# Which queue asks for the activations' stores: SyncE's or ScalarE's

## The chip, the cores and the metric

The kernel runs on one core of one Trainium2 chip. The metric is the device time of one execution in microseconds (us), the median over several runs. The core has five engines that each work through their own instructions in order: TensorE (PE, matmuls; its weight loads are shown as PEld), VectorE (DVE), ScalarE (ACT), GpSimd (POOL) and SyncE (SP). They meet only at semaphores. SP, ACT and POOL can ask for DMA transfers; the profile shows them as queues of their own (q1 for SP, q10 for ACT, q0 for POOL), all carried by the same 16 DMA engines.

## The reference

Two sequences of 512 tokens (a prompt and a sample, width 1024, float32) go through one encoder layer each: layer norm; a projection; a Fourier mix and a windowed attention, gated and merged; a second norm; and then a "PEER" expert layer, a gated embedding term and a last norm. The expert layer is the part that matters here:

```
s1, i1 = top_k(scores_1, 16); s2, i2 = top_k(scores_2, 16)   # 8 heads, 128 keys per side
fs, fi = top_k(all 16 x 16 sums, 16)                          # 16 of 16384 experts for a head
gate = softmax(fs)
act  = gelu(x . u[expert])            # u: 16384 x 1024
out  = sum over heads and choices of gate * act * v[expert]   # v: 16384 x 1024
```

## The kernel before, in words

All 16384 rows of `u` are multiplied densely with all 512 tokens of a sequence. Every float32 operand is split into a large and a small part, so one product takes three matmuls (`three`, L1295). The 16384 experts form 128 tiles (`EXPERT_TILES`) of 128 experts; one tile is 24 matmuls of 128x512 into one PSUM bank (two banks take turns).

The order is: layer of the prompt (s = 0); **first pass** of the prompt over 128 tiles of `u`; layer of the sample (s = 1); first pass of the sample; and then one **second pass** over 128 tiles of `v` for the sample. The prompt has no dense second pass: its 512 chosen rows of `v` per token row are gathered by POOL (`fetch_rows`, L853) and added by DVE (`add_rows`, L939) all through the sample's work, and its chosen activations are gathered by POOL from DRAM (`fetch_value`, L843).

A tile n of a first pass is made so:

- SP loads `u_t[n]` into one of four slots of `u_raw` (`load_u`, L387; `DEEP` = 4, 512 KB a tile).
- ACT rounds it into `w_hi` (`split_u`, L688; two slots). In the prompt's pass POOL subtracts to make `u_lo` (L815, four slots), and SP stores it (`lo_dram`, L460). In the sample's pass SP loads `u_lo` back instead (L494).
- PE multiplies (L1566 or L1596), and counts `w_used`.
- ACT applies the gelu from PSUM into `act_t[:, n % 4, :]` (`gelu`, L713). Before it writes a slot it waits on `act_stored[n % 4]`: the store of tile n - 4 must have landed in DRAM.
- SP waits for that gelu and stores the 128x512 slot (256 KB) to `act_dram[s, n]` (`store_act`, L390). This wait stands in SP's order behind the loads for later tiles, and ahead of those of the next tile.

ACT's order in both first passes is `split_u(n + 1)`, `gelu(n)`, and then what else the tile has. So `split_u(n + 2)` comes right after `gelu(n)`. PE waits at tile n for `w_hi` and `u_lo` of n, and for the gelu of n - 2 (its bank).

In the sample's pass the tiles 55 to 118 carry more: DVE spreads the chosen gates into one-hot tiles, PE multiplies 8 small matmuls a tile (L1602), ACT copies them (`gates_out`, L740), and every fourth tile SP stores a piece of 2 MB (`g_dram`, L501; 16 pieces). At n = 121 (`FIRST_LOADS_AT`) ACT itself waits until all pieces have landed, and then asks on its own queue for the first two groups of gates for the second pass:

```
if n == FIRST_LOADS_AT:
    act.wait_ge(g_stored, 16 * PIECES)
    for group in range(2):
        act.dma_start(g_in[group][:], g_dram[...]).then_inc(g_back[group], 16)
```

Each group is 2 MB, in runs of 1 KB. In tiles 124 to 127 SP already asks for `v` and for `act_in` of the second pass (L496, L504). After the prompt's pass SP asks for the first three weight pairs of the sample's layer (`load_pair`, L366, called at L472, L474 and L478), 1 MB each; pair 0 needs the stores of `u_lo` of tiles 124 and 125 to have landed and tile 125 to be multiplied, pair 1 needs tile 127.

In the second pass ACT rounds `v` (`split_v`), DVE makes `ga`, `v_lo` and `a_lo` (L1266, L1269, L1271), and PE does 24 matmuls a tile into all eight banks.

Of the kernel before, what the change touches and what calls it, by code (L numbers as in the profile page):

```python
# [70 lines left out]
DEEP = 4  # L71
# [81 lines left out]
def encoder(nc, x, p_t, weights, u_t, v_rows, keys_t, sink, emb_g, emb_b, ln1_g, ln1_b, ln2_g, ln2_b,  # L153
            identity, key_iota, group_dft, token_dft, attn_bias, out):
    ln_params = [(emb_g, emb_b), (ln1_g, ln1_b), (ln2_g, ln2_b)]
    with ExitStack() as ctx:
# [199 lines left out]
        def _(sp):  # L356
# [30 lines left out]
            def load_u(n):  # L387
                sp.dma_start(u_raw[:, n % DEEP, :], u_t[n]).then_inc(u_in[n % DEEP], 16)

            def store_act(s, n):  # L390
                sp.wait_ge(act_made, 2 + s * EXPERT_TILES + n + 1)
                sp.dma_start(act_dram[s, n], act_t[:, n % DEEP, :]).then_inc(act_stored[n % DEEP], 16)

            def load_act(n):
                slot = n % DEEP
                sp.wait_ge(act_stored[slot], 16 + deep_landed(EXPERT_TILES + n, slot))
# [15 lines left out]
            for s in range(SEQS):  # L412
                base, mu = s * STREAM, s * STREAM + LAYER_TILES
                if s == 0:
                    for tt in range(NT):
                        sp.dma_start(resid0[:, tt, :], x[0, cols_of(tt), :]).then_inc(x_in[tt], 16)
                        if tt == 0:
                            load_ln(0)
                    load_layer(s, 0, 8)
                else:  # L420
                    load_layer(s, PAIRS, 8)
                    sp.wait_ge(w_lo_made[1], made(base - 1))
                    sp.wait_ge(row_i_made, NT)
                    for slot in range(DEEP):
                        sp.wait_ge(act_stored[slot], 16 + 16 // DEEP * EXPERT_TILES)
                sp.dma_start(gdft[:], group_dft).then_inc(mix_in, 16)
                sp.dma_start(bias[:], attn_bias).then_inc(mix_in, 16)
                load_layer(s, 8, MERGE_AT)
                sp.dma_start(dft[:], token_dft.rearrange("c (t p) n -> p c t n", p=P)).then_inc(dft_in, 16)
                load_ln(3 if s else 1)  # L430
                load_layer(s, MERGE_AT, MERGE_AT + 6)
                if s:
                    sp.wait_ge(m_lo_made, 2 + KD + 1)
                    for tt in range(NT):
                        sp.dma_start(resid1[:, tt, :], start_dram[tt]).then_inc(start_in, 16)
                load_layer(s, MERGE_AT + 6, QUERY_AT + 2)
                sp.wait_ge(w_used, made(base + QUERY_AT - 1))
                sp.wait_ge(m_lo_made, 2 + KD * (s + 1))
                sp.dma_start(keys[:], keys_t).then_inc(keys_in, 16)
                sp.dma_start(pt_raw[:], p_t[s]).then_inc(pt_in, 16)  # L440
                load_layer(s, QUERY_AT + 2, LAYER_TILES)
                for slot in range(DEEP):
                    load_u(slot)
                if s == 0:
                    for j in (LAYER_TILES - 2, LAYER_TILES - 1):
                        sp.wait_ge(w_lo_made[1], made(j))
                        keep_w(j)
                    sp.wait_ge(ple_added, 2)
                    for tt in range(NT):
                        sp.dma_start(resid_dram[tt], resid0[:, tt, :]).then_inc(resid_stored, 16)  # L450
                    for tt in range(NT):
                        sp.dma_start(early[:, tt, :], x[1, cols_of(tt), :]).then_inc(x_in[tt], 16)
                    load_ln(2)
                    for n in range(EXPERT_TILES):
                        sp.wait_ge(w_lo_made[0], made(mu + n))
                        sp.wait_ge(w_lo_made[1], made(mu + n))
                        if n + DEEP < EXPERT_TILES:
                            load_u(n + DEEP)
                        if reloaded(n):
                            sp.dma_start(lo_dram[n], u_lo[n % DEEP][:].bitcast(F32)).then_inc(u_lo_stored[n % DEEP], 16)  # L460
                        store_act(s, n)
                        if n == EXPERT_TILES - 16:
                            sp.wait_ge(ln_done, NT * 3)
                            for tt in range(NT):
                                sp.dma_start(start_dram[tt], early[:, tt, :]).then_inc(start_stored, 16)
                    for k in range(2):
                        if kept_before(EXPERT_TILES + k):
                            sp.wait_ge(u_lo_stored[k], 16 * kept_before(EXPERT_TILES + k))
                    sp.wait_ge(w_used, made(mu + EXPERT_TILES - DEEP + 1))
                    for slot in range(2):  # L470
                        sp.wait_ge(w_kept[slot], 16 + 32 * len(range(slot, LAYER_TILES, 2)))
                    load_pair(0)  # L472
                    sp.wait_ge(w_used, made(mu + EXPERT_TILES - 1))
                    load_pair(1)  # L474
                    for k in range(2, DEEP):
                        if kept_before(EXPERT_TILES + k):
                            sp.wait_ge(u_lo_stored[k], 16 * kept_before(EXPERT_TILES + k))
                    load_pair(2)  # L478
                    sp.wait_ge(start_stored, 16 * NT)
                else:  # L480
                    for k in range(DEEP):
                        sp.wait_ge(w_used, made(mu - 3 if k < 2 else mu - 1))
                        if reloaded(k):
                            sp.dma_start(u_lo[k][:].bitcast(F32), lo_dram[k]).then_inc(u_lo_back[k], 16)
                    load_ln(LN2_LOAD)
                    for n in range(EXPERT_TILES):
                        sp.wait_ge(w_hi_made, STREAM + n + 1)
                        if not reloaded(n):
                            sp.wait_ge(w_lo_made[1], 2 + STREAM + made_upto(n))
                        if n + DEEP < EXPERT_TILES:  # L490
                            load_u(n + DEEP)
                        if n + DEEP in RELOADED:
                            sp.wait_ge(w_used, made(mu + n))
                            sp.dma_start(u_lo[n % DEEP][:].bitcast(F32), lo_dram[n + DEEP]).then_inc(u_lo_back[n % DEEP], 16)  # L494
                        if n + DEEP >= EXPERT_TILES:
                            load_v(n + DEEP - EXPERT_TILES)  # L496
                        done, left = divmod(n - GATES_AT, PIECE_BATCHES)
                        if left == 0 and 0 < done <= PIECES:
                            piece = done - 1
                            sp.wait_ge(g_copied, 4 + 2 * PIECE_BATCHES * done)  # L500
                            sp.dma_start(g_dram[piece], g_tile[:, piece % 2]).then_inc(g_stored, 16)  # L501
                        store_act(s, n)
                        if n >= EXPERT_TILES - DEEP:
                            load_act(n - EXPERT_TILES + DEEP)  # L504
                    for n in range(EXPERT_TILES - DEEP):
                        sp.wait_ge(v_lo_made, n + 1)
                        load_v(n + DEEP)
                        sp.wait_ge(ga_made, n + 1)
                        load_act(n + DEEP)
                        if n % G_GROUP == G_GROUP - 1 and n // G_GROUP + 2 < EXPERT_TILES // G_GROUP:  # L510
                            load_g(n // G_GROUP + 2)
                    for tt in range(NT):
                        sp.wait_ge(ln_done, NT * 5 + tt + 1)
                        sp.dma_start(out[1, cols_of(tt), :], resid1[:, tt, :]).then_inc(stored, 16)
# [3 lines left out]
        def _(act):  # L518
# [43 lines left out]
            for s in range(SEQS):  # L562
# [150 lines left out]
                def gelu(n):  # L713
                    slot = n % DEEP
                    act.wait_ge(w_used, made(mu + n))
                    act.wait_ge(act_stored[slot], deep_landed(e0 + n, slot))
                    act.activation(act_t[:, slot, :], ps[:, n % 2, :], ACT.Gelu).then_inc(act_made, 1)  # L717

                def gate_exps(tt):
                    act.wait_ge(gate_x_made, NT * s + tt + 1)  # L720
# [2 lines left out]
                if s == 0:  # L723
                    for n in range(EXPERT_TILES):
# [5 lines left out]
                        if n == NORM_AT:  # L730
                            for tt in range(NT):
                                deviation(2, tt)
                    continue

                def chosen_out(tt):
# [29 lines left out]
                for n in range(EXPERT_TILES):  # L765
# [22 lines left out]
                    if 0 <= batch < GATE_BATCHES:  # L788
                        gates_out(batch)
                        if rows_at_batch(batch) >= HK * (prompt_norms + 1):  # L790
                            deviation(4, prompt_norms)
                            prompt_norms += 1

                for n in range(EXPERT_TILES):
                    if n:
                        split_v(n)
                    if rows_at(n) >= HK * (prompt_norms + 1):
                        deviation(4, prompt_norms)
                        prompt_norms += 1
# [915 lines left out]
```

## Time and profile before

| what | value |
|---|---|
| median of 3 runs | 3379.34 us (3376.19 to 3380.81) |
| profiled execution, device time | 3365.84 us |
| its span, first to last instruction | 3364.0 us |
| granted TensorE clock, mean | 0.982 |
| PE busy | 3211.4 us, 95% |
| ACT busy | 1027.3 us, 31% |
| DMA queues: SP's q1, POOL's q0, ACT's q10 | 708.80 MB, 272.96 MB, 4.19 MB |

The span is cut by the kernel's order: the prompt's first pass runs from about 551 to 1253 us, the sample's from about 1800 to 2638 us, the second pass after that. Busy shares are averages; the waits of each stretch, and the order of instructions inside it, say what sets the time there. A wait marked "issue" is one for which the profile shows no releaser. For a DMA the timeline shows the time in which the asking engine was held by it, not the transfer.

### The profile page before, as it was taken

Reading aid. Unit: us, or ns where it says so; the run is one execution under the profiler, and the core shown is the slowest. Engines: PE = TensorE matmul, PEld = TensorE weight load, DVE = VectorE, ACT = ScalarE, POOL = GpSimd, SP = SyncE. Lnnn points to the kernel's source line nnn. Section 1 sums busy time; section 2 is a strip of 40 time slices with the busy share of each in tenths; the row PEclk is TensorE's granted clock in tenths of the full one; section 3 lists DMA queues with packets and bytes.
Section 4 is the critical chain, followed back from the end, with each engine's and each line's share of the span. In section 5 each row is a group of like instructions: output and inputs, shape, how many; then the busy total and the mean of one; then the engine's idle time right before and its main releaser. Section 6 shows DMA issues by size and latency. Waiting matters only on the chain.

```text
span 3364.0 us, 40491 instructions
## 1 busy us (share of the span) xinstructions
PE 3211.4 (95%) x14740; PEld 2635.9 (78%) x14740; DVE 1965.2 (58%) x3363; ACT 1027.3 (31%) x1427; POOL 1852.8 (55%) x1430
## 2 busy tenths in 40 slices
PE   6999899999999998899999999999997999999998
PEld 5677687888888877478878888888886877887786
DVE  3521315995100000855648997888885677887788
ACT  2432222333322221410102333444453222332222
POOL 3034334655544432676474332776776788888871
PEclk9999899999999999999999999999998999999999
DMA  6268678777777875599689998999999999999995
GB/s 237 98 210 275 217 240 303 244 238 243 241 244 239 251 244 214 155 353 345 255 326 354 310 325 292 372 392 394 393 394 408 361 334 328 347 359 341 344 346 181
DMA packets 322538, 988.38 MB, mean 294 GB/s; under 512 B 46896, under 2 KB 80176, under 8 KB 310960
## 3 DMA queue, kind: packets, MB, share of 16 engines
q1 hardware_dynamic: 226960, 708.80, 60.2%
q0 software_dynamic: 91264, 272.96, 22.4%
q10 hardware_dynamic: 4128, 4.19, 0.4%
q8 instruction: 110, 1.80, 0.2%
q14 instruction: 76, 0.62, 0.1%
HBM read 737.28 MB, written 248.51 MB: 293 GB/s over the span
## 4 chain that ended last, share of the span: by engine, by line
PE 50%; POOL 20%; issue 20%; DVE 6%; DMA 3%; another core or an unknown queue 1%; DVEq 1%; SPq 0%; ACT 0%; POOLq 0%; ACTq 0%
PE ps L1297 15%; PE ps L1299 15%; PE ps L1298 15%; POOL value L849 7%; POOL v_row L866 7%; POOL w_lo L815 4%; PE ps L1602 3%; DVE acc L954 2%; POOL u_lo L815 1%; DMA v_row<-in_v_rows,row_i 1%; DMA pair<-pair_dram 1%; DMA pair_dram<-w_lo 0%; DMA act_in<-act_dram 0%; DMA lo_dram<-u_lo 0%
## 5 line engine op out<-in xcount | busy, mean ns | idle before, releaser
L1297 PE MATMUL ps<-xt_hi,w_hi 128*128 128x512 f32 (+1 forms) x2424 | 989.4, 408 | 31.2 <-issue 19.3
L866 POOL DMA_INDIRECT v_row<-in_v_rows,row_i x512 | 663.4, 1296 | 510.6 <-DVE acc L954 389.1
L1298 PE MATMUL ps<-xt_lo,w_hi 128*128 128x512 f32 (+1 forms) x2424 | 941.1, 388 | 0.0
L954 DVE SCALAR_TENSOR_TENSOR acc<-v_row,share,acc 128x1024 f32<-128x1024 f32 x512 | 657.9, 1285 | 299.3 <-DMA v_row<-in_v_rows,row_i 225.0
L1299 PE MATMUL ps<-xt_hi,u_lo 128*128 128x512 f32 x2048 | 801.5, 391 | 0.0
L849 POOL DMA_INDIRECT value<-act_dram,value_i x512 | 643.7, 1257 | 229.0 <-issue 155.7
L815 POOL TENSOR_TENSOR u_lo<-u_raw,w_hi 128x512 fp32r<-128x512 f32 x256 | 360.0, 1429 | 344.9 <-ACT w_hi L698 337.9
L1297 PEld LDWEIGHTS ps<-xt_hi,w_hi 128*128 128x128 f32 x2424 | 460.5, 190 | 110.0 <-issue 22.0
L1298 PEld LDWEIGHTS ps<-xt_lo,w_hi 128*128 128x128 f32 x2424 | 460.5, 190 | 71.4 <-issue 0.2
L1299 PEld LDWEIGHTS ps<-xt_hi,u_lo 128*128 128x128 f32 x2048 | 385.5, 188 | 82.1
L717 ACT ACTIVATE act_t<-ps 128x512 f32<-128x512 f32 x256 | 153.1, 598 | 968.9 <-PE ps L1299 874.8
L1297 PE MATMUL ps<-w_hi,a_hi 128*128 128x512 f32 x1008 | 395.4, 392 | 15.4 <-DVE a_lo L1271 15.3
L1299 PE MATMUL ps<-w_hi,a_lo 128*128 128x512 f32 x1008 | 393.7, 391 | 0.0
L1298 PE MATMUL ps<-u_lo,a_hi 128*128 128x512 f32 x1008 | 393.7, 391 | 0.0
L815 POOL TENSOR_TENSOR w_lo<-w_raw,w_hi 128x512 fp32r<-128x512 f32 x138 | 180.9, 1332 | 360.1 <-ACT w_hi L534 360.1
L698 ACT ACTIVATE w_hi<-u_raw 128x1024 fp32r<-128x1024 f32 x256 | 272.3, 1063 | 62.4 <-PE ps L1299 25.4
L920 DVE TENSOR_TENSOR xt_lo<-ps,xt_hi 128x512 fp32r<-128x512 f32 x32 | 20.3, 681 | 406.3 <-ACT xt_hi L544 406.3
L760 ACT ACTIVATE w_hi<-u_raw 128x1024 fp32r<-128x1024 f32 x126 | 133.6, 1060 | 372.6 <-PE ps L1299 368.3
L1297 PEld LDWEIGHTS ps<-w_hi,a_hi 128*128 128x128 f32 x1008 | 190.2, 189 | 60.4 <-DVE u_lo L1269 17.4
L1602 PEld LDWEIGHTS ps<-hot_row,hot_col 128*128 128x128 f32 x1024 | 192.2, 188 | 44.6
L1299 PEld LDWEIGHTS ps<-w_hi,a_lo 128*128 128x128 f32 x1008 | 190.1, 189 | 40.1
L1298 PEld LDWEIGHTS ps<-u_lo,a_hi 128*128 128x128 f32 x1008 | 190.4, 189 | 38.9
(220 smaller groups left out, 4117.5 us busy)
## 6 DMA issues: line engine op xcount, KB each, us to landing
u_raw<-in_u_t SPq DMA_DIRECT2D x256, 512.0 KB
pair<-pair_dram SPq DMA_DIRECT2D x69, 1024.0 KB
lo_dram<-u_lo SPq DMA_DIRECT2D x128, 512.0 KB, 5.3
act_dram<-act_t SPq DMA_DIRECT2D x256, 256.0 KB
u_lo<-lo_dram SPq DMA_DIRECT2D x128, 512.0 KB
u_raw<-in_v_rows SPq DMA_DIRECT2D x128, 512.0 KB
w_raw<-in_weights SPq DMA_DIRECT2D x69, 512.0 KB, 5.1
pair_dram<-w_hi SPq DMA_DIRECT2D x69, 512.0 KB, 5.7
```

The costliest lines, as they stand in the source:

```text
L698: act.activation(w_hi[:, (mu + n) % 2, :], u_raw[:, slot, :], ACT.Copy).then_inc(w_hi_made, 1)
L717: act.activation(act_t[:, slot, :], ps[:, n % 2, :], ACT.Gelu).then_inc(act_made, 1)
L760: act.activation(v_hi, u_raw[:, n % DEEP, :], ACT.Copy).then_inc(v_hi_made, 1)
L815: pool.tensor_tensor(lo[:, here], raw[:, here], hi[:, here].bitcast(F32), ALU.subtract).then_inc(w_lo_made[half], 1)
L849: pool.indirect_dma_start(out=value[:, tt, k:k + 1], out_offset=None, in_=values, in_offset=bass.IndirectOffsetOnAxis(ap=value_i[:, tt, k: ...
L866: pool.indirect_dma_start(out=v_row[:, i % ROWS_DEEP, :], out_offset=None, in_=v_rows, in_offset=bass.IndirectOffsetOnAxis(ap=row_i[:, tt, ...
L920: dve.tensor_tensor(xt_lo[there], ps[:, n % 4, :].rearrange("p (k t) -> p k t", k=4), xt_hi[there].bitcast(F32), ALU.subtract).then_inc(xt ...
L954: dve.scalar_tensor_tensor(out=there, in0=v_row[:, i % ROWS_DEEP, :], scalar=share[:, tt, k:k + 1], in1=there, op0=ALU.mult, op1=ALU.add). ...
L1297: pe.matmul(where, lh, rh, start=first, stop=False)
L1298: pe.matmul(where, lh, rl, start=False, stop=False)
L1299: return pe.matmul(where, ll, rh, start=False, stop=last)
L1602: mm = pe.matmul(ps[:, 4 + 2 * (batch % 2) + k // 4, cols_of(k % 4)], hot_col[:, batch % 2, k, :], hot_row[:, batch % 2, k, :], start=True ...
```

## The change

The store of an activation tile is no longer asked for by SP. ACT asks for it on its own queue, one tile later: after `gelu(n)` it asks for the store of tile n - 1. The last tile's store follows after the loop of the prompt's pass, and ahead of the second pass for the sample's. SP's `store_act` goes, and with it SP's wait for the gelu in each tile.

```diff
-            def store_act(s, n):
-                sp.wait_ge(act_made, 2 + s * EXPERT_TILES + n + 1)
-                sp.dma_start(act_dram[s, n], act_t[:, n % DEEP, :]).then_inc(act_stored[n % DEEP], 16)
...
                         if reloaded(n):
                             sp.dma_start(lo_dram[n], u_lo[n % DEEP][:].bitcast(F32)).then_inc(u_lo_stored[n % DEEP], 16)
-                        store_act(s, n)
...
                             sp.dma_start(g_dram[piece], g_tile[:, piece % 2]).then_inc(g_stored, 16)
-                        store_act(s, n)
                         if n >= EXPERT_TILES - DEEP:
                             load_act(n - EXPERT_TILES + DEEP)
...
                     act.wait_ge(act_stored[slot], deep_landed(e0 + n, slot))
                     act.activation(act_t[:, slot, :], ps[:, n % 2, :], ACT.Gelu).then_inc(act_made, 1)
+                    if n:
+                        store_act(n - 1)
+
+                def store_act(n):
+                    act.wait_ge(act_made, 2 + e0 + n + 1)
+                    act.dma_start(act_dram[s, n], act_t[:, n % DEEP, :]).then_inc(act_stored[n % DEEP], 16)
...
+                    store_act(EXPERT_TILES - 1)
                     continue
...
+                store_act(EXPERT_TILES - 1)
                 for n in range(EXPERT_TILES):
                     if n:
                         split_v(n)
```

## Rows read from the trace of the kernel before

**Rows 1.** The page, part 1: busy us, share of the span, instructions of each engine.
```profile
PE 3211.4 (95%) x14740; PEld 2635.9 (78%) x14740; DVE 1965.2 (58%) x3363; ACT 1027.3 (31%) x1427; POOL 1852.8 (55%) x1430
```

**Rows 2.** PE's waits (total, times, longest us) in 540:700, 1240:1330, 2560:2640, 2640:2800.
```profile
PE ps L1297 <- POOL u_lo L815: 2.0, 3, 1.6
...
PE ps L1297 <- DMA pair<-pair_dram: 2.9, 1, 2.9
...
PE ps L1297 <- issue: 19.3, 1, 19.3
...
PE ps L1297 <- DVE a_lo L1271: 3.1, 4, 1.3
```

**Rows 3.** Timeline of one tile, prompt's pass: start, us, engine, line, operation, idle before.
```profile
801.62 0.60 ACT L717 ACTIVATE act_t<-ps 128x512 f32<-128x512 f32 x1 [3.89 <-PE ps L1299]
...
802.11 1.05 ACT L698 ACTIVATE w_hi<-u_raw 128x1024 fp32r<-128x1024 f32 x1
...
802.25 0.32 SPq L392 DMA_DIRECT2D act_dram<-act_t  x1
...
802.66 0.38 SPq L388 DMA_DIRECT2D u_raw<-in_u_t  x1
...
803.25 2.54 POOL L815 TENSOR_TENSOR u_lo<-u_raw,w_hi 128x512 fp32r<-128x512 f32 x2 [2.90 <-ACT w_hi L698]
...
807.06 0.60 ACT L717 ACTIVATE act_t<-ps 128x512 f32<-128x512 f32 x1 [3.89 <-PE ps L1299]
```

**Rows 4.** The stores at L392: ns to ask for one, min/median/max, first and last start.
```profile
L392 SPq DMA_DIRECT2D act_dram<-act_t x256: 319/320/1692, 565.3 to 2633.3; - x128
```

**Rows 5.** Timeline of POOL, 540:620: the slowest pair of subtractions.
```profile
606.44 5.84 POOL L815 TENSOR_TENSOR u_lo<-u_raw,w_hi 128x512 fp32r<-128x512 f32 x2 [0.75 <-ACT w_hi L698]
```

**Rows 6.** Timelines of POOL, SP and PE at the end of the prompt's pass.
```profile
1243.88 2.54 POOL L815 TENSOR_TENSOR u_lo<-u_raw,w_hi 128x512 fp32r<-128x512 f32 x2 [2.90 <-ACT w_hi L698]
...
1253.76 0.32 SPq L392 DMA_DIRECT2D act_dram<-act_t  x1
...
1260.04 0.55 PE L1297 MATMUL ps<-xt_hi,pair 128*128 128x256 f32 x1 [2.93 <-DMA pair<-pair_dram]
```

**Rows 7.** Chain that ended last, same place: start, us, what.
```profile
1254.26 5.65 DMA pair<-pair_dram
```

**Rows 8.** The page, part 6: DMA issues, KB each, median us from issue to landing.
```profile
lo_dram<-u_lo SPq DMA_DIRECT2D x128, 512.0 KB, 5.3
```

**Rows 9.** Timeline of ACT, 2540:2640: gelus of tiles 121, 122, 123 and 125, and L775.
```profile
2578.57 0.60 ACT L717 ACTIVATE act_t<-ps 128x512 f32<-128x512 f32 x1 [3.89 <-PE ps L1299]
2583.40 18.57 ACTq L775 DMA_DIRECT2D g_in<-g_dram  x2
...
2603.04 0.58 ACT L717 ACTIVATE act_t<-ps 128x512 f32<-128x512 f32 x1
...
2610.91 0.60 ACT L717 ACTIVATE act_t<-ps 128x512 f32<-128x512 f32 x1 [6.34 <-issue]
...
2621.79 0.60 ACT L717 ACTIVATE act_t<-ps 128x512 f32<-128x512 f32 x1 [3.89 <-PE ps L1299]
```

**Rows 10.** Busy time by stretch; after POOL: granted clock, DMA share, GB/s.
```profile
2584.00:2590.00 6.00, 0.00 (x0) 0.00 (x0) 2.57 (x2) 0.00 (x0) 2.28 (x2) 0.74 1.04 408
```

**Rows 11.** The two requests at L775: ns to ask, min/median/max.
```profile
L775 ACTq DMA_DIRECT2D g_in<-g_dram x2: 392/9264/18137, 2583.4 to 2583.8; - x2
```

**Rows 12.** The page, part 3: ACT's queue over the span: packets, MB, share of 16 engines.
```profile
q10 hardware_dynamic: 4128, 4.19, 0.4%
```

**Rows 13.** DMA queues in 2583:2603 (two rows), 2603:2625, 2634:2638.
```profile
q1 hardware_dynamic: 1103, 3.44, 43.7%
q10 hardware_dynamic: 954, 0.98, 14.0%
...
q10 hardware_dynamic: 2316, 2.36, 32.6%
...
q10 hardware_dynamic: 115, 0.11, 7.8%
```

## The prediction, made before the change was run

> **What bounds the kernel now.** I read the page's busy times first: TensorE is busy for 3211 of 3364 us and ScalarE for 31% [rows 1], so an edit counts only where it opens or closes one of TensorE's few gaps. TensorE's waits, asked stretch by stretch, list those gaps [rows 2]. In the two first passes, which the change touches, there are four places: 2.0 us at the start of the prompt's pass (POOL's `u_lo` late), 2.9 us at its end (the sample's first weight pair not landed), 19.3 us late in the sample's pass, and none in all the tiles between. Behind the sample's pass the second pass has 3.1 us of small waits on DVE. Then I read the timeline of one tile for the slack on ScalarE's path, and the timelines and queue tables around the two larger gaps.
>
> The 19.3 us gap is the one to understand. ScalarE ends the gelu of tile 121, waits until the gates' pieces have landed, asks at 2583.40 for two 2 MB loads, and is held for 18.57 us [rows 9]; the first request took 0.39 us and the second 18.14 [rows 11]. The queue table says why: in 2583 to 2603 ScalarE's queue moved 954 packets of 1 KB and SyncE's 1103 of about 3 KB [rows 13], nearly the same number, as if the DMA engines took a packet from each queue in turn. Of the 4096 packets asked for (4.19 MB in all, [rows 12]) some 3100 were still queued when the second request came back. So my reading is that a queue holds about 3100 outstanding packets and the second request waited for room. The rest drained slowly: 2316 packets in 2603 to 2625, and the last ones in 2634 to 2638 [rows 13]; both groups had landed at about 2636.
>
> **Steady tiles: one more request on ScalarE.** One tile is 5.44 us (807.06 - 801.62, [rows 3]). The request lands between gelu(n) and split_u(n + 2). On SyncE it holds for 0.32 us by the median and 1.69 at most [rows 4]; ScalarE's is taken as the same, from 0 (it may overlap the gelu that is still running) to 1.69. The wait in it, for gelu(n - 1), is over since a tile. What is late if it isn't hidden: `w_hi`, then POOL's subtraction, then TensorE's tile n + 2. POOL starts at 803.25 and each half takes 1.27, so the first half is there at 804.5 and is used when the next tile starts at about 807.0: slack 2.5 us. So 256 x 0.32 = 82 us of requests lie beside matmuls and cost 0. Where DVE's work slows POOL, a pair takes up to 5.84 us [rows 5]; first half ready at 609.4, second at 612.3, wanted at about 610.3 and 613.0: slack still 0.7 to 0.9, more than 0.32. Behind the request nothing else of ScalarE's is urgent. In the gates' tiles it has more work, but at 31% busy over the span also room. I take 0, bounds 0 and +2 (a handful of tiles where 1.69 meets a slack of 0.7).
>
> **Steady tiles: SyncE loses its wait.** Today the load of u for the next tile follows the store (802.25, then 802.66, [rows 3]), so it is asked for when the gelu is done. Afterwards it goes when `u_lo` is made, some 2 us sooner. TensorE waits for neither in the middle of the passes [rows 2], so the gain is 0. At the start of the prompt's pass, where it does (2.0 us), the queue is full: the store of tile 0 stood behind u of tile 4, and on its own queue shares the DMA engines with it. 256 KB at the 408 GB/s of [rows 10] are 0.6 us. I take +0.6, bounds -2.0 (the whole gap) and +1.3 (two stores).
>
> **The end of the prompt's pass.** SyncE asks for pair 0 only after the last store, that is after the last gelu: store at 1253.76, pair 0 at 1254.26, 5.65 us to land, and TensorE idles 2.93 us before 1260.04 [rows 6, 7]. Without the store SyncE is held by the last `u_lo` (POOL ends at 1246.42) and by landings of `u_lo` stores, 5.3 us each by the median [rows 8], of tiles 124 and 125, asked for a tile or more earlier. So pair 0 goes out near 1247 and is there near 1253, before TensorE is ready at 1257.1. Gap gone: **-2.9**. Next in line is pair 1, which waits for tile 127 (about 1252.9) and lands near 1259, wanted a tile later: in time. Bounds -2.9 and 0.
>
> **Tiles 119 to 123: the long request.** The stores leave SyncE's queue, so three of them (those asked for between the last gates' piece and the request, 3 x 256 KB) now go beside the piece and not behind it: the piece lands up to 786 KB / 408 GB/s = 1.9 us later. Against that, SyncE's backlog during the request is three stores (384 packets) shorter. With 1103 - 384 = 719 packets at the turn-taking rate of 1103 / 20 = 55 a us it lasts 13 us, in which ScalarE's queue drains as many; the other 235 of its 954 go at 105 a us or more (2316 / 22, [rows 13]) in 2 us. The request holds for some 15.3 us instead of 18.5. Together -1.3; I take -0.7, bounds -4 and +2.
>
> **Tiles 121 to 125: a store behind 4 MB.** This is the term that decides. The store of tile 121 is now asked for by ScalarE after gelu(122), that is right after the long request, on the same queue. gelu(125) may not write its slot until that store has landed, and today it starts at 2621.79 [rows 9]. If packets of one queue go in order, the store lands only after both 2 MB loads. Today they are through at 2636. In the new kernel SyncE's queue is lighter in 2603 to 2625 by the stores, and what it asks for after tile 127's `w_hi` isn't asked for while ScalarE waits. So the 4096 - 954 - 2316 = 826 packets left at 2625 go at about 130 a us (between the 105 seen and what one queue alone could do) in 6.4 us: about 2631, less the 0.7 above; the store's own 256 KB (0.6 us) and its landing (1 us) give gelu(125) at about 2632. Behind it on ScalarE stand split_u(127), gelu(126) and all of the second pass. TensorE's tile 127 would start at 2621.8 + 5.4 = 2627.2; now `w_hi` for it is there at 2632 + 0.5 + 1.05 = 2633.6 (both steps as in [rows 3]). Stall 6.4 us. The clock adds to it: in the stretch after TensorE stopped at 2584 the granted clock was 0.74 by the mean [rows 10], which is 2.9 of 6 us at the full and the rest at the lower level (2.4 and 1.2 GHz), and the first tile after the stop took 2610.91 - 2603.2 = 7.7 us instead of 5.44 [rows 9, 3]. [...] Term: **+8.6**. Bounds: 0, if the queue drains all of its 3100 packets at 150 a us (landed by 2625); +14.3, if the loads are through at 2636 as today (gelu at 2637.7, stall 12.1, clock 2.2).
>
> The Trainium skill, "DMA: Bandwidth & Descriptors", section "Queues, rings and completion order", says that each DMA engine goes round the queue rows with work, a packet at a time, and consumes the descriptors of one ring in order. By that rule the term above stands, and the equal packet counts of the trace agree. The same page's "Issuing engines are not separate DMA queues" says that asking from several engines saves only the sequencer's issue time; taken alone it would leave the small terms and no stall. No row shows a 256 KB store behind a long load on one queue.
>
> **The sum.** 0 + 0.6 - 2.9 - 0.7 + 8.6 = +5.6. On the profiled execution, 3365.84 (span 3364.0 and 1.84 around it), that is 3371.4. That execution lies 13.5 us under the median of the runs shown, so on the median: 3379.34 + 5.6 = 3385 us.
>
> **Rivals.** *The store lands in time* (0.15): the queue drains fast enough after 2603, or packets don't queue in order. For it speaks that SyncE asks for less then; against it, 2316 packets in 22 us. Then -3.0: 3376. *The other side, faster* (0.10): the 19.3 us gap itself shrinks, because the backlog that the long request fights is 384 packets shorter, and the gates' piece isn't later. Price -4.0 (its lower bound), with pair 0's -2.9 and the start's gap closed in part, -1: 3371.5. It decides only if the store of tile 121 lands before about 2625.6, since otherwise tile 127 takes it back. *More comes back than is gained* (0.20): the loads end no sooner than today, and the request finds the queue full and holds ScalarE: +14.3 - 3.5 + 1 to +3: 3391 to 3395. *The change has no visible effect* (0.05): terms cancel or the gap at 1260 is only moved to the layer's next wait: 3379.
>
> **How the numbers follow.** The forecast's own case has 0.50, at +2 to +10. What can be told from no change here is 0.2%, 6.8 us. Slower by more: nearly half of the forecast's case (0.22), and nearly all of the larger stall (0.18): 0.40. Faster by more: 0.08 of the faster rival and a little of the one above it: 0.11. Within: 0.49. Eight times in ten it should lie from -4.3 to +16.7: 3375 to 3396.
>
> **What would show it.** On ScalarE's timeline, the gelu of tile 125 with an idle time of about 14 us instead of 3.89, and TensorE idle for about 6 us before tile 127, a granted clock under 1 after it. In the queue table, q10 with 71 MB. SyncE's first pair asked for near 1247 and no gap before the sample's first tile. L775 held for 15 to 19 us. ScalarE's requests at about 0.32 us each, and no new waits of TensorE on POOL between 620 and 1240. I am wrong if gelu(125) starts on time (then 3376 or less), or if TensorE waits in the steady tiles.

## The result, and the profile after

Over 15 runs of each, the changed kernel takes 3389.75 us (median; 3372.89 to 3409.96), the one before 3378.87 us (3368.85 to 3396.38). The ratio is 1.0034, 95% interval 1.002 to 1.0048: slower by 11.5 us (7 to 16). Predicted were 3385 us and +5.6 us, in a range of 3375 to 3396.

The profiled execution has a span of 3399.1 us, 35 us over that of before. That is far more than the medians differ, so I don't read the whole span as the change's; which part is scatter comes below.

The page of the changed kernel shows that the stores did move. Part 3, queue: packets, MB, share of 16 engines (before: [rows 12]):

```profile
q1 hardware_dynamic: 190096, 641.67, 53.8%
q0 software_dynamic: 91264, 272.96, 22.3%
q10 hardware_dynamic: 40992, 71.32, 5.5%
```

ScalarE's timeline around the long request, from tile 121's gelu to tile 125's (before: [rows 9]; the request of the groups is now at L776, a store's at L717):

```profile
2603.16 0.60 ACT L711 ACTIVATE act_t<-ps 128x512 f32<-128x512 f32 x1 [3.89 <-PE ps L1301]
2603.16 0.34 ACTq L717 DMA_DIRECT2D act_dram<-act_t  x1
2605.88 17.42 ACTq L776 DMA_DIRECT2D g_in<-g_dram  x2
2623.41 1.06 ACT L692 ACTIVATE w_hi<-u_raw 128x1024 fp32r<-128x1024 f32 x1 [19.65 <-issue]
2623.52 16.40 ACTq L717 DMA_DIRECT2D act_dram<-act_t  x1
2624.37 0.58 ACT L711 ACTIVATE act_t<-ps 128x512 f32<-128x512 f32 x1
2640.02 1.06 ACT L692 ACTIVATE w_hi<-u_raw 128x1024 fp32r<-128x1024 f32 x1 [15.07 <-issue]
2640.13 1.20 ACTq L717 DMA_DIRECT2D act_dram<-act_t  x1
...
2649.57 0.60 ACT L711 ACTIVATE act_t<-ps 128x512 f32<-128x512 f32 x1 [7.06 <-issue]
...
2659.33 0.60 ACT L711 ACTIVATE act_t<-ps 128x512 f32<-128x512 f32 x1 [8.21 <-DMA act_dram<-act_t]
```

The store of tile 121 is asked for at 2623.52, and its request alone holds ScalarE for 16.40 us. (In the program it comes after gelu(122), which starts at 2624.37: the request waits only for gelu(121), and starts ahead of the compute instruction before it.) Behind the request in ScalarE's order stands `split_u(124)` (2640.02), and TensorE's tile 124 needs what it makes. gelu(125) then waits 8.21 us for that store to land. TensorE's gaps in the same stretch, and two at the prompt's pass (before: [rows 2, 6]):

```profile
575.53 0.77 PE L1299 MATMUL ps<-xt_hi,w_hi 128*128 128x512 f32 x1 [4.82 <-POOL u_lo L817]
...
1256.90 0.38 PE L1299 MATMUL ps<-xt_hi,pair 128*128 128x256 f32 x1 [0.54 <-DVE xt_lo L922]
...
2624.56 0.77 PE L1299 MATMUL ps<-xt_hi,w_hi 128*128 128x512 f32 x1 [16.01 <-issue]
2641.17 0.76 PE L1299 MATMUL ps<-xt_hi,w_hi 128*128 128x512 f32 x1 [8.44 <-issue]
2660.97 0.47 PE L1299 MATMUL ps<-xt_hi,w_hi 128*128 128x512 f32 x1 [0.56 <-issue]
```

The matmuls of 0.77 us instead of 0.39 or 0.47 stand at the lower clock: the granted clock is 0.50 (1.2 GHz) in 575 to 578 and again in 2641 to 2646.5. So the second stop, of 8.44 us, cost a second slow tile: gelu(124) comes 8.4 us after tile 124's start (2649.57 - 2641.17) where a tile is 5.44.

A measure of the tail that leaves the scatter out is the time from the last gate copy to the last gelu. The tiles' rows of the kernel before and then of the changed one (line, ns, first to last start):

```profile
L748 ACT ACTIVATE g_tile<-ps x128: 1091/1149/1210, 2100.5 to 2563.4; 128x512 f32<-128x512 f32 x128
L717 ACT ACTIVATE act_t<-ps x256: 578/598/602, 558.9 to 2632.7; 128x512 f32<-128x512 f32 x128
```

```profile
L749 ACT ACTIVATE g_tile<-ps x128: 1040/1154/1232, 2122.7 to 2587.9; 128x512 f32<-128x512 f32 x128
L711 ACT ACTIVATE act_t<-ps x256: 577/598/602, 554.4 to 2666.7; 128x512 f32<-128x512 f32 x128
L717 ACTq DMA_DIRECT2D act_dram<-act_t x256: 325/327/16396, 559.9 to 2667.4; - x128
```

Before 2632.7 - 2563.4 = 69.3 us, changed 2666.7 - 2587.9 = 78.8: +9.5. (A wait just behind the last gelu, at the start of the second pass, isn't in this measure; where one is long, it is named beside it.) The last row also gives the price of an undisturbed request on ScalarE: 0.33 us by the median. No wait of TensorE between 700 and 1240 us is listed in either kernel, so those there, one a tile, cost nothing.

### The profile page after: what moved, and what is told of

The parts are those of the page before. It is cut to its first block, busy times and chain, and to the rows that moved or that the text cites. A ratio compares the mean times of both kernels' runs of the same rounds, so it can differ in the third digit from the quotient of the medians.

```text
span 3399.1 us, 40491 instructions
## 1 busy us (share of the span) xinstructions
PE 3219.8 (95%) x14740; PEld 2639.7 (78%) x14740; DVE 1965.5 (58%) x3363; ACT 1028.1 (30%) x1427; POOL 1837.4 (54%) x1430
## 4 chain that ended last, share of the span: by engine, by line
PE 57%; issue 17%; POOL 17%; DVE 3%; DMA 3%; another core or an unknown queue 2%; DVEq 1%; ACT 0%; SPq 0%; POOLq 0%; ACTq 0%
PE ps L1299 18%; PE ps L1301 17%; PE ps L1300 17%; POOL v_row L868 6%; POOL value L851 6%; POOL w_lo L817 4%; PE ps L1604 3%; DMA pair<-pair_dram 1%; DVE acc L956 1%; DMA v_row<-in_v_rows,row_i 1%; DMA pair_dram<-w_lo 0%; DMA u_lo<-lo_dram 0%; PE ps L1522 0%; DMA lo_dram<-u_lo 0%
## 5 line engine op out<-in xcount | busy, mean ns | idle before, releaser
L851 POOL DMA_INDIRECT value<-act_dram,value_i x512 | 628.9, 1228 | 224.1 <-issue 155.8
L1299 PE MATMUL ps<-w_hi,a_hi 128*128 128x512 f32 x1008 | 394.0, 391 | 18.6 <-DVE a_lo L1273 18.6
```

The costliest lines, as they stand in the source:

```text
L851: pool.indirect_dma_start(out=value[:, tt, k:k + 1], out_offset=None, in_=values, in_offset=bass.IndirectOffsetOnAxis(ap=value_i[:, tt, k: ...
L1299: pe.matmul(where, lh, rh, start=first, stop=False)
```

## The experiments

Ten runs follow, of eight new kernels; the changed kernel and one of the new ones ran twice. Each was measured beside the kernel before, on the same chip. Where "tail" stands below, it is the time from the last gate copy to the last gelu, read as above.

**Only the prompt's stores on ScalarE.** SyncE keeps `store_act` in the sample's pass:

```diff
-                    if n:
+                    if n and s == 0:
                         store_act(n - 1)
```

> Only the prompt's pass has its stores on ScalarE's queue; the sample's stores stay with SyncE. Theory (the whole loss sits behind the long request in the sample's pass): no loss, 0 to -3 us against before, and the first weight pair of the sample's layer is asked for near 1247 as in the changed kernel, with no gap before the layer's first tile. The 6 us so won may be lost again at the stall before the attention's transposes (both profiles leave it at 1353.9). Rival (the longer layer of the sample, 22 us between 1430 and 1820 in the changed kernel's profile, comes from the change): slower by 5 us or more.

Measured: ratio 0.9998 (0.9973 to 1.0022). Tail 2655.0 - 2584.9 = 70.1 us, no held store. So the loss isn't in the prompt's pass, within 8 us. The pair's gap did go:

```profile
582.16 0.77 PE L1303 MATMUL ps<-xt_hi,w_hi 128*128 128x512 f32 x1 [4.48 <-POOL u_lo L821]
...
1263.65 0.39 PE L1303 MATMUL ps<-xt_hi,pair 128*128 128x256 f32 x1 [0.54 <-DVE xt_lo L926]
```

but the first of these rows is a cost I had sized at 0.6 us. It stands in every profile in which the prompt's stores are ScalarE's (3.9 to 5.0 us in eight of them) and is 1.6 to 2.6 us in the four in which they are SyncE's.

Neither the gain at the pair nor the loss at the start can be seen a little further on. TensorE's next long wait is for DVE's `probs`, ahead of the attention's transposes (the kernel before, then the changed one):

```profile
1353.85 1.94 PE L1464 MATMUL ps<-ident,probs 128*128 128x128 f32 x8 [18.79 <-DVE probs L1108]
...
1353.90 1.94 PE L1466 MATMUL ps<-ident,probs 128*128 128x128 f32 x8 [23.80 <-DVE probs L1110]
```

Both end at 1353.9, but the changed kernel's pass had begun 3.7 us earlier: from the first `u` matmul to there it is 803.1 us before and 806.9 changed (807.0 in this run, where it ends at 1360.64). Over all profiles it is 806.8 to 808.2 us in the eight profiles with the prompt's stores on ScalarE, and 803.1 to 810.5 in the four with them on SyncE.

**Tiles 121 to 127 by SyncE.** As changed, but no store follows the long request on ScalarE's queue. In SyncE's loop `if n >= FIRST_LOADS_AT: store_act(s, n)` comes back, and ScalarE has:

```diff
-                    if n:
+                    if n and (s == 0 or n - 1 < FIRST_LOADS_AT):
                         store_act(n - 1)
```

> As changed, but the stores of the sample's tiles 121 to 127 are asked for by SyncE again, so no store follows the two 2 MB loads on ScalarE's queue. Theory: ScalarE isn't held after the long request, the gap of 8.4 us before tile 124 and the idle 8.2 us before gelu(125) are gone, TensorE's gap at the long request stays at 16 to 19 us; the time is that of before or up to 5 us under it. Rival (one more request in each tile costs ScalarE's path something in the gates' tiles): slower than before by 3 us or more although the tail is clean.

Measured: ratio 0.997 (0.9949 to 0.9991), 10 us under before and so further than the theory allowed; its tail:

```profile
L755 ACT ACTIVATE g_tile<-ps x128: 1089/1154/1225, 2109.7 to 2574.1; 128x512 f32<-128x512 f32 x128
L717 ACT ACTIVATE act_t<-ps x256: 579/599/604, 555.2 to 2641.3; 128x512 f32<-128x512 f32 x128
L723 ACTq DMA_DIRECT2D act_dram<-act_t x249: 326/332/359, 560.7 to 2589.3; - x125
```

67.2 us, and no request of its 249 held over 0.36 us. Seven stores moved back, and the whole loss is gone. The 10 us below before had no place in the trace, so the same kernel ran again:

> The kernel with tiles 121 to 127 of the sample by SyncE once more, since its first interval (0.9949 to 0.9991) lets it be anything from even to 17 us faster. Its trace showed no place that gains 10 us: the prompt's start loses 3 to 4, the layer's start wins 2.9, the long request's gap is 2.4 shorter. By the sum of the trace it should be within 5 us of before; by the first measurement 10 us under it.

Measured: ratio 0.9997 (0.9974 to 1.002), tail 2651.2 - 2581.2 = 70.0 us. The first measurement's gain didn't come back; the two intervals overlap between 0.9974 and 0.9991. The kernel is as fast as the one before, and not shown to be faster.

**The changed kernel again.**

> The changed kernel once more, for a second profile and on the same chip as the next three. Theory: in the sample's pass the time from the long request (2 x 2 MB on ScalarE's queue) to the last gelu is again some 11 us more than the 49 to 50 us that it takes where no store follows it on that queue, with a store's request held for 15 us or more and gelu(125) waiting for a store. The sample's layer, which was 22 us longer in the first profile, should come out anywhere in 746 to 769 us (attention's transposes to the first gate copy), because it scatters in all kernels. Ratio to before 1.002 to 1.005. Rival (that layer is part of the cost): again 765 us or more.

Measured: ratio 1.0046 (1.0025 to 1.0067).

```profile
L749 ACT ACTIVATE g_tile<-ps x128: 1040/1150/1223, 2102.8 to 2569.1; 128x512 f32<-128x512 f32 x128
L711 ACT ACTIVATE act_t<-ps x256: 578/598/603, 558.6 to 2648.6; 128x512 f32<-128x512 f32 x128
L717 ACTq DMA_DIRECT2D act_dram<-act_t x256: 326/327/16450, 564.1 to 2649.2; - x128
```

Tail 79.5 us, and again one request held, for 16.45 us. The sample's layer, from the attention's transposes (1357.24) to the first gate copy (2102.8), took 745.6 us here, 768.8 in the first profile of the same kernel, and 746.6 and 771.2 in two profiles with before's code up to there (of the kernel before, and of the last but one experiment's second kernel). So those 22 us are scatter, and the rival falls.

**Only the sample's stores of tiles 0 to 120 on ScalarE.**

> Only the sample's stores of tiles 0 to 120 on ScalarE's queue; the prompt's and the last seven with SyncE. It has neither the prompt's longer start nor the layer's earlier pair. Theory: TensorE's wait on u_lo at the start of the prompt's pass is 1.5 to 2 us again and the wait for the first pair 2.5 to 2.9 us; the time is that of before less the 2 to 3 us of the shorter gap at the long request. If the full-DMA tiles of the sample gain by stores that don't stand in SyncE's queue, it is 5 us or more faster.

Measured: 1.0012 (0.9992 to 1.0033). Tail 2642.9 - 2575.4 = 67.5 us; TensorE's wait on `u_lo` 2.57 us, on the pair 3.38, both back and each somewhat longer than expected. TensorE's gap at the long request was 15.86 us, as in all kernels with the sample's stores off SyncE's queue (15.9 to 16.9), against 19.3 and 19.8 with them on it. That shorter gap isn't visible in the time, which the interval puts between 3 us under before and 11 over. Stores off SyncE's queue gain no 5 us in the full-DMA tiles.

**What a queue holds.** In the kernel before and in the changed one, the second group is asked for after the first pass instead of at tile 121 (`first_gates(group)` is the old request for one group, now a function):

```diff
                         act.wait_ge(g_stored, 16 * PIECES)
-                        for group in range(2):
-                            ...
+                        first_gates(0)
...
+                first_gates(1)
                 for n in range(EXPERT_TILES):
                     if n:
                         split_v(n)
```

> The kernel before, with the second 2 MB group of gates asked for by ScalarE only after the first pass, ahead of the second. Both theories of the queue say that the first request comes back in 0.4 us, as it did. TensorE's gap of 19.3 us should go, and the clock's 2.2 us with it: up to -21 us, less what the DMA engines, full in that stretch, hold back of u (so between -10 and -21). If the gap is the gates' landing and not the request, it stays and the time is that of before.

> The changed kernel, with the second group asked for late as well. It tells two readings of the queue apart. Reading A (a queue holds about 3100 packets of 1 KB): the store of tile 121, asked for 5 us behind one group of 2048 packets, is not held; it lands behind the group, gelu(125) idles some 5 us and TensorE loses 0 to 4 us. Reading B (a request comes back only when all but about 1000 packets of those before it are gone): that store's request is held for about 12 us and TensorE stops for some 8 us at tile 124. Against before: A -15 to -20 us, B -5 to -12 us.

ScalarE's timeline of the second of them, from the one 2 MB request on:

```profile
2600.82 0.39 ACTq L767 DMA_DIRECT2D g_in<-g_dram  x1
2602.70 0.60 ACT L711 ACTIVATE act_t<-ps 128x512 f32<-128x512 f32 x1 [0.33 <-issue]
2602.70 17.98 ACTq L717 DMA_DIRECT2D act_dram<-act_t  x1
...
2642.57 0.60 ACT L711 ACTIVATE act_t<-ps 128x512 f32<-128x512 f32 x1 [11.23 <-DMA act_dram<-act_t]
```

Reading A, mine of the prediction, wanted no hold here: only 2048 packets stood ahead. The store was held for 17.98 us, so A falls. In that time ScalarE's queue moved 950 packets, so the request came back with some 1100 ahead of it. That is reading B, with a longer hold than the 12 us that I had expected: TensorE stopped for 13.78 us at tile 124. B explains [rows 11] as well: the second request came back after about 950 packets, which left some 1100 of the first. In the changed kernel the store came back later than B's figure, with 4096 - 1067 - 2292 = about 740 left, counted so (ScalarE's queue from the long request to its end, and in the store's hold; of the first row's 1168 some 100 are of the store before), and in its second profile, counted in the same way, with about 540:

```profile
q10 hardware_dynamic: 1168, 1.31, 22.5%
...
q10 hardware_dynamic: 2292, 2.33, 43.5%
```

Times: before with the late group 0.9979 (0.9957 to 1.0), changed with it 0.9984 (0.9961 to 1.0008). The first is 7 us under before, at most 14, where I had expected 10 to 21. TensorE now waits for data instead (2560 to 2660); that the pause had let the DMA engines catch up is my reading:

```profile
PE ps L1300 <- DVE a_lo L1274: 7.7, 1, 7.7
PE ps L1300 <- DMA u_lo<-lo_dram: 5.3, 3, 2.1
```

The times of the two kernels can't be told apart, although the second has a held store and the first has none: over 2560 to 2710 TensorE waits 15.2 us in the first and 18.4 in the second. So the length of a hold isn't by itself the time that it costs.

**Packets or bytes.** As many bytes as before, 4 MB, but read as 16 KB contiguous for each partition, in the changed kernel and in the one before. These are other gates than the second pass needs, so the sample's result isn't the layer's; no work is left out:

```diff
-                            act.dma_start(g_in[group][:], g_dram[:, :, rows, :].rearrange("c j i t -> j c i t")).then_inc(g_back[group], 16)
+                            act.dma_start(g_in[group][:].rearrange("j c i t -> j (c i t)"), g_dram[group].rearrange("j i t -> j (i t)")).then_inc(g_back[group], 16)
```

> The changed kernel; the two 2 MB requests of ScalarE read the same number of bytes from DRAM, but 16 KB contiguous for each partition instead of 16 runs of 1 KB (so the gates that the first two groups multiply with are the wrong ones; nothing is left out). Reading B (a request is held while more than about 1000 packets stand ahead of it in its queue): the packets become 4 KB and 512 a request, so neither the second request nor the stores behind it are held, TensorE's gaps of 16 and 8 us before tiles 123 and 124 go, and about 2 to 10 us of waits for data are left. Against before -5 to -15 us. Rival (what counts is bytes in the queue, or the full DMA engines): requests are held as before, 17 us and 16 us, and the time is that of the changed kernel.

> The same in the kernel before: the second request isn't held, the 19.3 us gap goes or shrinks to waits for u. With reading B it is as fast as the run with few packets in the changed kernel, within 4 us, since with no hold the queue that the stores take no longer matters; 5 to 15 us under before. Rival: 18 us of hold as before, no change of the time.

ScalarE's requests for the groups and for all stores in the changed kernel so edited, and the whole of ScalarE's queue in the edited kernel before:

```profile
L775 ACTq DMA_DIRECT2D g_in<-g_dram x2: 326/397/468, 2606.8 to 2607.2; - x2
...
L717 ACTq DMA_DIRECT2D act_dram<-act_t x256: 326/328/356, 566.8 to 2659.6; - x128
```

```profile
q10 hardware_dynamic: 288, 4.19, 0.3%
```

4.19 MB in 288 packets instead of 4128, and nothing is held, neither the second group nor a store. So it is packets that fill a queue, not bytes, as far as an edit tells that also makes each of them longer. (I had expected 512 packets a group; it is 128 or so.) The changed kernel's tail fell from 78.8 and 79.5 to 2659.0 - 2589.1 = 69.9 us. The time was a miss: 1.002 (1.0 to 1.004) and 0.9989 (0.997 to 1.0007), no 5 to 15 us gained. The gaps came back as waits for data; in the changed kernel so edited:

```profile
2627.74 0.76 PE L1298 MATMUL ps<-xt_hi,w_hi 128*128 128x512 f32 x1 [6.81 <-DMA u_lo<-lo_dram]
...
2660.31 0.76 PE L1298 MATMUL ps<-w_hi,a_hi 128*128 128x512 f32 x1 [13.31 <-DVE a_lo L1272]
```

The second of these waits lies just behind the last gelu, outside the tail. I had also expected the two kernels within 4 us of each other, since with no hold the queue of the stores should no longer matter. They came out some 10 us apart, the changed one slower, with intervals that barely touch; TensorE's waits in the stretch are 20.1 us there and 10.9 in the edited kernel before (5.8 for `u_lo`, 2.8 for `a_lo`, 2.3 unnamed). So taking the hold away didn't clearly take the loss away, as moving the seven stores did. Whether the stores behind the long load cost something besides the hold is open.

**The best of both.** Stores of tiles 121 to 127 by SyncE and the second group late:

> Tiles 121 to 127 by SyncE and the second group of gates asked for after the pass: nothing stands behind a long request on ScalarE's queue at all. No hold, no gap of 16 to 19 us; as in the kernel before with the late group, TensorE then waits for DMA in pieces (about 8 of the 19 us come back before the second pass ends). Against before: -5 to -12 us, the fastest of all, if the prompt's start and the layer's start cancel.

Measured: 1.0006 (0.9986 to 1.0026), tail 2647.0 - 2584.5 = 62.5 us, 7 us under before. TensorE then waited 14.0 us for DVE's `a_lo` ahead of the second pass, outside the tail. So the 5 to 12 us weren't gained. No kernel of the study is shown to beat the one before.

## Why the prediction was right, and which step of it was not

The direction and the place were right: a store that stands behind the long request on ScalarE's queue. The way in which it costs time was right only in part, as the last term shows. Moving just those seven stores back takes the tail from 79 us to 67 to 70 and the time from 1.0034 and 1.0046 to 0.997 and 0.9997. By the terms of the sum:

- *One more request a tile, 0.* Right: 0.33 us each, and TensorE's list of the prompt's steady tiles stays empty. In the sample's tiles the changed kernel has 1.9 us of waits for ScalarE (`g_tile` 1.4, `act_t` 0.5) that the kernel before hasn't; that is inside my bounds of 0 and +2.
- *The start of the prompt's pass, +0.6.* Mis-sized: the gap grew from 1.6 to 4.8 us, and the tile behind it ran in part at the lower clock (0.50 in 575 to 578, where the kernel before has 1.00 throughout 574 to 583). From the first u matmul (547.02) to the layer's first tile (1256.90) less its gap it is 709.3 us, and 706.4 before (550.76 to 1260.04 less 2.93): +3. That all stores share the engines with u of tile 4 is my reading; that the cost goes with the prompt's stores is shown by the twelve profiles.
- *The first pair, -2.9.* Right: SyncE asked at 1246.25, and the gap went from 2.93 to 0.54 with another releaser. Together with the start, the prompt's pass is even or a microsecond worse; and neither shows at the wait for `probs` behind it, so that the two may cost and gain nothing in the end.
- *The long request, -0.7.* Better than that: held 17.4 us (before 18.6), TensorE's gap 16.0 and 16.6 us instead of 19.3. The last piece landed in 13.3 us instead of 15.4 (asked at 2592.63, ScalarE on at 2605.88), where I had it 1.9 us later.
- *The store behind 4 MB, +8.6.* The place was right, the mechanism in part. I let the store wait only for its landing and saw TensorE stop once, for 6.4 us at tile 127. The late landing came, with 8.21 us of idle time before gelu(125) where I had 14, but it cost TensorE 0.6 us. The cost was another: the request itself is held, at once and for 16.4 us, so TensorE stops at tile 124 for 8.4 us, with 3 us lost to the lower clock behind it. Sum 12.0. The step that failed is "a queue holds about 3100 outstanding packets": it took the second request's hold for the limit of the whole queue, where it was set by what stood ahead of the request. I had the held request among the rivals, at 0.20 and 3391 to 3395 us, not in the forecast; the measured 3389.75 lies nearer to that rival than to my 3385. That the sum fits is partly luck: one stall stood in for another of about its size.

Terms as measured, from one profile of each: +3 - 2.4 - 3.3 + 12.0 = +9.3; by the ratio of all runs +11.5 (7 to 16). The rates of 130 and 150 packets a us, with which I let the queue drain, stood in no row; in the store's hold 2292 packets went in 16.6 us, 138 a us, while SyncE's queue moved only 288.

That the two queues take turns packet by packet, which the Trainium skill states ("DMA: Bandwidth & Descriptors", section "Queues, rings and completion order"), agrees with [rows 13], 954 packets beside 1103; that the page's packet is the one that the profile counts, no run shows. The Trainium skill also says that asking from several engines saves only issue time (same page, "Issuing engines are not separate DMA queues"). As a bound, which would have left the small terms and no stall, that doesn't hold here: by the rows above one of the moved stores cost ScalarE 16.4 us of issue time.

## What to carry to other kernels

Before a transfer is moved to an engine that computes, look at what else is asked for on that engine's queue, and count packets, not bytes: a request behind a load in many small runs holds the engine with all its work, even where its own data is small and nobody waits for it. A gap that a held request makes can be hiding a full DMA: three kernels without the gap of 19.3 us came out 7 and 4 us faster than before and 2 us slower by their ratios, none clear of the noise, and their traces show waits for data in its place. And with spans that scatter by 20 us in a stretch that the edit doesn't touch, compare stretches, not spans.

## What the runs showed of the hardware that I had not expected

A DMA request from ScalarE comes back in 0.33 to 0.4 us where nothing long stands ahead of it in its queue, and is held behind many packets: with 2048 packets of 1 KB ahead it was held for 17.98 us, in which 950 went; with 4.19 MB in 256 packets nothing was held. It came back with some 1100 packets still ahead there and in the kernel before, but only with some 740 and 540 behind both loads, in the two profiles of the changed kernel. So there is no single figure in these runs, and why is open; so is whether SyncE's queue has such a limit. The sample's layer scatters between 746 and 771 us with the same code, with short waits of all engines without a visible releaser; their cause wasn't looked for.
